# Products of a tile of zeros ahead of nine of TensorE's waits, in an eight-core hybrid decoder layer

### What is the reference?

```python
h = rmsnorm(x, norm1_g)
z = einsum('btd,de->bte', h, w_in)
qa, ka, va, qm, km, vm, om, gif, ga, gb = split(z)       # attention, mLSTM, gates
o_att, kv = attention of three groups, windows (128, 512, 2048), dilations (1, 4, 16)
state, h_m = mlstm(qm, km, vm, ig, lf)                    # chunks of 64 tokens
ya = o_att @ w_att_out
yb = (sigmoid(om) * h_m) @ w_m_out
mixed = sigmoid(ga) * ya + sigmoid(gb) * yb
x = x + mixed @ w_o
h = rmsnorm(x, norm2_g)
y = x + (silu(h @ w_gate) * (h @ w_up)) @ w_down
```

### Which lines change?

GpSimd first clears a new tile `idle` (128 x 256, float32). At nine places of its list TensorE multiplies the tile by itself, 2 to 12 times (45 in all), into the bank that the next unit will overwrite; nobody reads the result. Behind unit 0 this waits for the cleared tile alone, elsewhere for the reader of that bank. All other instructions stay, in their order. A float32 product shows in the trace as two records.

```diff
+        self.idle = sb("idle", [P, 256])
...
         for w, u in enumerate(self.kq):
             at[self.turned(u)].insert(0, ("turn", w))
+        ahead = lambda u, name, n: at[u].insert(at[u].index(name), ("fill", n))
+        at[0] += [("fill", 8)]
+        at[3] += [("fill", 3)]
+        ahead(4, next(x for x in at[4] if x[0] == "norm"), 2)
+        at[4] += [("fill", 5)]
+        ahead(first["vm0"] + 5, ("gates", 1), 5)
+        ahead(first["vm1"] + KD, ("state", 1), 12)
+        ahead(first["om1"] + 1, ("smp", 1), 3)
+        ahead(first["ga0"] + 13, ("value", 3), 3)
+        at[first["wo1"] + 3] += [("fill", 4)]
         self.at = at
...
+    def fill_pe(self, u, count):
+
+        pe = self.nc.tensor
+        if u == 0:
+            pe.wait_ge(self.s["idle_set"], 1)
+        else:
+            self.wait(pe, self.units[u - 1].free)
+        for _ in range(count):
+            pe.matmul(self.ps[:, (u + 1) % 2, 0:256], self.idle[:, 0:P], self.idle[:], start=True, stop=True)
...
             for u in units:
                 core.pe_unit(u)
                 for name, i in core.at[u]:
-                    if name in steps:
+                    if name == "fill":
+                        core.fill_pe(u, i)
+                    elif name in steps:
                         steps[name](i)
...
         @block.gpsimd
         def _(pool):
+            pool.memset(core.idle[:], 0.0).then_inc(core.s["idle_set"], 1)
             core.split_pool(0)
```

More of the change, by code:

```diff
@@ L201, in __init__ @@
         self.plan_steps()
-        names = ("g_ea kq_sq mean_in c_in wif_in xown_in mask_in kc_in cs_in x_sq x_red x_sum x_rs x_gained rs_set rs_rows rs_rowd x_normed mm "
+        names = ("idle_set g_ea kq_sq mean_in c_in wif_in xown_in mask_in kc_in cs_in x_sq x_red x_sum x_rs x_gained rs_set rs_rows rs_rowd x_normed mm "
                  "w_used ev ev_d ones_set acc_set g_mm g_ab g_ln g_rows g_exp g_tr g_trd g_bc g_bcd nrm kq_tr "
```

### Where does the old version spend its time?

The page is one execution under the profiler, slowest core; times in us unless marked ns, Lnnn a source line. Parts: engine busy times, 40 slices in busy tenths (PEclk is TensorE's granted clock), DMA queues, the critical chain, the costliest instruction groups (busy, mean ns, idle before and its releaser), DMA issues.

```text
span 666.0 us, 9193 instructions; the slowest of 8 cores (659.7 to 666.0 us)
## 1 busy us (share of the span) xinstructions
PE 608.6 (91%) x3808; PEld 499.4 (75%) x3808; DVE 300.8 (45%) x533; ACT 181.5 (27%) x348; POOL 143.1 (21%) x108
## 2 busy tenths in 40 slices
PE   2787999989995999999999998999989989998998
PEld 2565747768885988785554576988889979998997
DVE  3679963953004554567677875145413120000000
ACT  3543506343331245652311112024410120000000
POOL 3432445436560656530000000000000000000000
PEclk9797999988998999999999898799989989999999
DMA  8910293019709533023385576433338657778795
GB/s 239 328 76 0 62 222 64 0 31 222 127 1 252 122 85 139 5 75 118 128 251 179 193 246 206 143 128 127 126 128 269 240 204 290 264 279 297 218 274 165
DMA packets 19417, 108.60 MB, mean 163 GB/s; under 512 B 2560, under 2 KB 5504, under 8 KB 10112
## 3 DMA queue, kind: packets, MB, share of 16 engines
q1 hardware_dynamic: 19376, 108.02, 53.9%
HBM read 105.37 MB, written 13.64 MB: 179 GB/s over the span
## 4 chain that ended last, share of the span: by engine, by line
PE 69%; DMA 12%; DVE 11%; ACT 4%; issue 2%; POOL 0%; SPq 0%; ACTq 0%; DVEq 0%
PE ps L362 33%; DMA w<-i_w_pieces 8%; PE ps L380 8%; PE ps L381 7%; PE ps L382 7%; DMA w<-i_w_down 2%; DMA xa<-i_xa 2%; PE ps L726 2%; DVE xsq L679 2%; DVE sc L1135 2%; PE ps L1196 2%; PE ps L339 1%; PE ps L1120 1%; PE ps L953 1%; PE ps L938 1%
## 5 line engine op out<-in xcount | busy, mean ns | idle before, releaser
L380 PE MATMUL ps<-w_hi,x_hi 128*128 128x512 f32 x272 | 114.2, 420 | 14.0 <-DVE w_lo L420 7.0
L444 POOL TENSOR_TENSOR x_lo<-xa,x_hi 128x512 fp32r<-128x512 f32 x68 | 95.3, 1405 | 139.3 <-ACT x_hi L438 139.3
L381 PE MATMUL ps<-w_lo,x_hi 128*128 128x512 f32 x272 | 111.2, 409 | 0.0
L382 PE MATMUL ps<-w_hi,x_lo 128*128 128x512 f32 x272 | 110.6, 407 | 0.0
L362 PE MATMUL ps<-mixed,w 128*128 128x129 f32 x832 | 97.3, 278 | 7.6 <-DMA w<-i_w_pieces 4.9
L362 PEld LDWEIGHTS ps<-mixed,w 128*128 128x128 f32 x832 | 95.6, 194 | 8.7 <-DMA w<-i_w_pieces 5.9
L362 PE MATMUL ps<-w,xr 128*128 128x512 f32 x176 | 79.2, 605 | 0.0
L380 PEld LDWEIGHTS ps<-w_hi,x_hi 128*128 128x128 f32 x272 | 53.6, 197 | 28.3 <-issue 15.8
L438 ACT ACTIVATE x_hi<-xa 128x512 fp32r<-128x512 f32 x68 | 42.4, 630 | 115.8 <-PE ps L382 101.5
L382 PEld LDWEIGHTS ps<-w_hi,x_lo 128*128 128x128 f32 x272 | 53.5, 197 | 13.1
L1382 DVE SCALAR_TENSOR_TENSOR acc<-w,xr,acc 128x512 f32<-128x512 f32 x77 | 60.8, 789 | 4.6 <-DMA w<-i_w_pieces 1.9
(11 more groups left out here) (242 smaller groups left out, 628.2 us busy)
## 6 DMA issues: line engine op xcount, KB each, us to landing
w<-i_w_pieces SPq DMA_DIRECT2D x70, 1024.0 KB, 7.2
w<-i_w_down SPq DMA_DIRECT2D x16, 704.0 KB, 6.9
xa<-i_xa SPq DMA_DIRECT2D x8, 512.0 KB, 18.5
o_cache<-i_cache SPq DMA_DIRECT2D x2, 1020.0 KB
xr<-i_xr SPq DMA_DIRECT2D x1, 1032.0 KB, 16.9
consts<-i_consts SPq DMA_DIRECT2D x1, 900.0 KB, 23.2
o_kv<-v SPq DMA_DIRECT2D x3, 256.0 KB
o_kv<-zt SPq DMA_DIRECT2D x3, 256.0 KB, 3.0
```

Of the source, the lines that this page charges most:

```text
L380: pe.matmul(out, x_hi, w_hi, start=(k == 0), stop=False)
L381: pe.matmul(out, x_hi, w_lo, start=False, stop=False)
L382: last = pe.matmul(out, x_lo, w_hi, start=False, stop=(k == KD - 1))
L444: pool.tensor_tensor(self.x_lo[q][:, half], self.x_part(v, half), self.x_hi[q][:, half].bitcast(F32), ALU.subtract).then_inc(s["xl_set"], 1)
```

### How fast was the old version?

| what | value |
|---|---|
| median of three runs | 668.52 us (665.84 to 669.34) |
| profiled execution, slowest core | 667.86 us |
| span in the profile, slowest core (7) | 666.0 us |
| spans of the eight cores | 659.7 to 666.0 us |
| mean granted clock, core 7 | 0.961 |
| TensorE busy (matmul) | 608.6 us, 91% |
| VectorE, ScalarE, GpSimd busy | 300.8, 181.5, 143.1 us |
| chain that ended last | TensorE 69%, DMA 12%, VectorE 11%, ScalarE 4% |

### Faster or slower?

The edit saved 1.0% of the run time.

| | before | after |
|---|---|---|
| median | 668.52 us (665.84 to 671.62, 7 runs) | 663.54 us (661.75 to 664.62 in six runs, 685.13 in one) |
| ratio, after to before | | 0.9898, 95% interval 0.9865 to 0.9932 |
| profiled execution, slowest core | 667.86 us | 664.62 us |
| span, slowest core | 666.0 us (core 7) | 662.7 us (core 6) |
| spans of the cores | 659.7 to 666.0 us | 653.4 to 662.7 us |

The kernel is faster by 1.0% by the ratio (0.7 to 1.4%); the two medians are 0.7% apart. In the last four experiments nearly every execution had cores at a lower clock (0.81 for 50 to 170 us of their profiles), so no time of theirs is used, only stages read core by core.

What follows compares the result with a forecast made beforehand. TensorE was taken as the bound (91% busy, 69% of the chain of waits). Start cost, gain at 60 us and five later gains, -2.8 + 2.8 - 4.4 = -4.4 us, gave 664.1 us, between 659.5 and 670.5.

Steps and rivals of the forecast that it cites:

- Half of the work at half clock comes back where products fill a wait: After TensorE's long waits: only half the low-clock time with real work returns, 10.7 us at most; the waits stay.
- The fill at the gates: After the gates: 2.7 us of work at half clock, of which 1.4 us could be given back.
- The start: Eight products behind unit 0 fill no wait and push units 1 to 3; 2.8 us charged, against 2.8 us gained.
- the drop at 60 us: After the wait at 55 to 60 us: about 5.6 us of work at half clock, 2.8 us to give back.
- The sampled token, 1.7 us from the drop at 410 us: At 410 us: 3.4 us of work at half clock, 1.7 us to give back.
- The drop at 424 us has no fill ahead of it and stays: The low-clock drops at 154, 380 and 424 us have no fill ahead of them, so they stay.
- Transfers would take part of the late gains: Late in the kernel: weight transfers take part of TensorE's gain, one reason to count 4.4 of 7.9 us.
- The rival, 672 us: Clock falls behind gappy fills, half-clock fills outlast waits: start costs 3.5 us, little returns, about 672 us; slower given 0.12.

Runs made afterwards that it cites:

- the last four experiments: Kernel before unchanged; that kernel plus three one-column products at the sampled token, run twice; between these, the whole change without its three products there. No ratio for any.

### Why was the prediction right, and where its steps were off?

The prediction was 664.1 us, 0.7% faster, and the kernel came to 663.54 us, 1.0% faster (0.7 to 1.4%). The sum came out; several of its terms did not, and it was partly luck that they cancelled: on the median of the cores TensorE was 2.7 us late at 80 us, where neither gain nor loss was forecast, and made up 8.0 us from there to the end, where 4.4 were.

**Main cause of the outcome.** Cores spent 50.8 us at half the TensorE clock before the change and 26.0 us after it. With the four early groups of products taken away the kernel took 660.6 us, with those four alone 668.7 us (ratio 1.002): the gain is that of the five later ones, and the early ones cost about 3 us of it. Not all of it is the clock kept through a wait: with every product cut to one column the ratio was still 0.9958 (0.9922 to 0.9994), so some 0.4 of the 1.0% needs no columns, and in the profile 2.3 us of the 5.3 us by which the last product comes earlier are gained in the last 120 us, which no product fills (below).

**Half of the work at half clock comes back where products fill a wait: right.** The forecast was 1.6 us at the mLSTM's state, 1.7 at the attention's last product and 1.5 behind `mixed`. Measured on the median of the cores: 9.45 to 7.61 us (1.84), 5.27 to 3.66 (1.61), 3.95 to 2.36 (1.59). With one column in place of 256 in every product, the state's stage stayed at 9.7 us and that behind `mixed` at 3.95, so at these two it is the streaming that keeps the clock, not the presence of an instruction. This fits what the Trainium skill says ("TensorE: Matmul & The Clock Gate", section "What's actually happening"): the default state is the throttled one, and activity releases it. At the attention's last product the clock stayed up on five of eight cores with one column also, against two before. In the four kernels with three 256-column products ahead of it the drop is on none of 32 cores; but with only three one-column products at the sampled token, some 70 us earlier, it was on none of eight cores in one execution and on four in another. So the products there are enough to prevent it, and a shift alone sometimes is.

**The fill at the gates, 1.4 us: too large.** The low stretch behind it is gone on two of eight cores only: 3.8 us at half clock to 2.6 on the mean. From 87 to 145 us, with the gates at 136, TensorE gained 0.5 us on the mean of the cores and nothing on the median. Its wait still ended in 1.3 us without work.

**The start, forecast as neither gain nor loss: wrong in size.** That eight products stood where TensorE doesn't wait was read rightly from the 0.14 us between the norm's product and unit 1. They took 3.70 us. With them taken out TensorE came to the norm's scales at 78.3 us instead of 82.4, and the kernel to 657.9 us (5.6 us less by the medians, 3.3 by the ratios): they cost 4.1 us by 80 us, not the 2.8 that I charged. The other term, 2.8 us back from the drop at 60 us, came to 1.4 us (78.3 us for 79.7 before). It was credited to real work, but much of what filled that stretch was products of zeros. At half clock five of them outlasted the wait:

```profile
58.89 1.21 PE L675 MATMUL ps<-idle 128*128 128x256 f32 x4 [2.02 <-ACT km_pre L542]
59.89 0.43 PE L686 MATMUL ps<-consts,xsq 128*128 128x1 f32 x2
60.18 3.90 PE L675 MATMUL ps<-idle 128*128 128x256 f32 x10
63.73 0.58 PE L381 MATMUL ps<-w_hi,x_hi 128*128 128x512 f32 x1
```

(Timeline of core 0 of the changed kernel.) The two products that should fill the norm's wait of 1.24 us themselves wait 2.02 us first, for ScalarE to read the bank that they write; the five behind the norm take 3.90 us, most of it at half clock, and unit 5 starts at 63.73 us, 3.0 us later than on the same core before. So it was on four cores; on the other four they ran at full clock, unit 5 started 2.1 us behind the first of them, and they ended with the wait. Time at half clock from 50 to 80 us fell from 7.7 to 1.7 us, and still TensorE was 2.7 us late at 80 us.

**The sampled token, 1.7 us from the drop at 410 us: wrong.** I took the wait of 2.1 us to be the one that the three products fill. They stand one step behind it; it remained 2.1 us, the low stretch behind it too (2.1 us on the mean, before and after), and from that wait to the token's sums TensorE took 1.0 us more (median), most of the products' own 1.3 us.

**"The drop at 424 us has no fill ahead of it and stays": wrong, by 2.6 us.** The stage there, from the sampled token's sums to the attention's first score, took 10.0 us before and 7.4 after, on the mean of the cores. No product of zeros fills anything in it. Windows of core 7 before:

```profile
424.00:426.00 2.00, 2.00 (x11) 0.50 0.94 324
426.00:428.00 2.00, 2.00 (x11) 0.50 0.97 307
```

What counted is when the core arrives: cores that run the same short products get another pattern of low stretches.

| kernel | that stage, eight cores, us | mean |
|---|---|---|
| before | 7.9, 11.2, 11.2, 9.0, 11.2, 9.0, 9.0, 11.2 | 10.0 |
| before, second profile (four cores disturbed) | 9.0, 11.2, 9.0, 8.9, 11.2, 8.9, 9.0, 11.2 | 9.8 |
| four early groups alone | 11.2, 11.2, 9.0, 11.2, 9.0, 6.3, 11.2, 9.0 | 9.8 |
| whole change | 6.3, 7.5, 9.0, 6.3, 7.6, 7.4, 9.0, 6.3 | 7.4 |
| all products of one column | 8.9, 6.3, 6.3, 6.3, 6.3, 6.3, 8.9, 9.0 | 7.3 |
| five later groups alone | 6.3, 6.3, 6.3, 9.0, 9.0, 7.5, 6.3, 6.3 | 7.1 |
| all but the eight behind unit 0 | 7.4, 7.7, 9.0, 6.3, 6.3, 7.6, 7.8, 9.0 | 7.6 |

11.2 us is one low stretch of 10.2 us that begins up to 0.8 us behind the stage's first product; 9.0 is two of 3.4, one begun up to 1.5 us before that product; 7.4 to 7.9 is one of 3.4 that begins 4.2 to 5.1 us behind it; 6.3 is none. So it is on every core of the table. With nothing but three one-column products at the sampled token, which push TensorE by 0.59 us at full clock and 1.14 at half, the four undisturbed cores took 6.3 to 7.4 us; with the whole change less these three, four cores took 8.9 to 11.2, though three of the other four, whose clock had been at 0.81 until 6 to 9 us ahead of the stage, took 6.3. So a delay of about a microsecond (1.3 us for 256 columns at full clock, 2.1 at half) took 2.6 us off this stage. That is not all gain: the products' own time and low stretches that move ahead of the stage stand against it. From the wait of 2.1 us to the attention's first score the cores took 22.6 us before (21.7 in the second profile) and 21.4 after, 1.3 us less. The sum had 1.7 us for the sampled token, from the other drop, so there the size came near by another path. The Trainium skill has the same effect for a kernel's start ("TensorE: Matmul & The Clock Gate", section "What's actually happening": the number of slow products varies between runs of one kernel with the phase of the gate); here the same instructions took 6.3 to 11.2 us in the middle of a kernel.

**Transfers would take part of the late gains: not seen.** The last 120 us took 121.7 us before and 118.3 after. But they took 119.4 to 120.9 in a second profile of the kernel before, 119.3 with only the early products and 117.7 with one column in every product. Some 1 to 2 us of this stage differ between executions; whether the rest follows from the change is open.

**The rival, 672 us, that the clock falls all the same and fills outlast their waits:** it is what happened at the start and only there. The four early groups alone came to 668.7 us. At the state, the attention's last product and `mixed` the clock did not fall behind the products, but for two of eight cores at the state.

### What carries over to other kernels?

Products of zeros pay where a long wait is followed by work that would run at half clock, and only as many as end, at half clock too, before the wait does; check in the trace that they stand directly ahead of the wait, since eight that stood behind it cost 4.1 us here by 80 us. Products that must wait for a bank's reader don't start where the idle time starts (2.0 us later here); whether a bank that is free would help was not tried. And before a gain is put down to the products, put one-column ones in their place, and compare the same stage on all cores: near short products a shift of about a microsecond changed one stage by 2.6 us, more than any fill gained.

### What was not expected of the hardware?

- The same instructions with no wait ended by another engine took 6.3, 7.5, 9.0 or 11.2 us from core to core (6.3, 7.5 and 9.0 in one execution of the changed kernel), by the pattern of low stretches (3.4 or 10.2 us long) alone.
- Three float32 products of one column, with their wait for the bank, cost TensorE 0.59 us at full clock, 1.14 at half; of 256 columns eight held up the next product by 3.35 us (0.42 us each) at full clock.
- The clock fell behind short products that ran back to back, with no idle time, as it does behind a long wait: between 150 and 170 us on every core of every kernel here (5.6 us at half clock on the mean before, 6.8 after).
